# One mixed order for the K/V units and the own projection units, own tensors in h's region, compression weights loaded during the down layer

## The chip, the cores and the metric

The kernel runs on the 8 cores of one Trainium2 chip. Every core runs the same program on its own share of the tokens, and the time is that of the slowest core, in device microseconds (us). On a core, TensorE (PE) multiplies matrices out of SBUF into PSUM, VectorE (DVE), ScalarE (ACT) and GpSimd (POOL) do the rest, and SyncE (SP) issues most of the DMA. The engines run each its own instructions in order and meet at semaphores.

## The reference, cut to what matters

The program is one layer of a decoder for a prompt of 512 tokens and 8 samples of 4 tokens (the model has 1024 columns, 8 heads of 64, 2 K/V groups):

```
h = x + 1/2 * gate1 * SwiGLU1(mod1(RMSNorm(x)))
u = mod2(RMSNorm(h))
q, three K/V sets, branch gates, conv (h, B, C), merge gates gA, gB = u W_in
A = NSA(compressed + selected + window keys, per-head branch gates) W_nsa_out
Bc = (B * conv3(C * h)) W_conv_out
h = h + gate2 * ((sig(gA) * A + sig(gB) * Bc) W_out)
h = h + 1/2 * gate3 * SwiGLU2(mod3(RMSNorm(h)))
y = RMSNorm_final(h)
```

The compressed keys come from an MLP over blocks of 32 rows: `gelu(rows @ w1 + position term) @ w2`, over the cached rows of the sample and over the prompt's own K/V rows. The modulation (shift, scale, gate) is `SiLU(c) W_ada + b_ada`. Data are float32. A weight is split into a high part and a remainder (both fp32r), and so is the activation; three matmuls (high by high, high by low, low by high) stand for one float32 matmul.

## The kernel before

Every core computes the first feed-forward layer (gate units, then the down layer) and the K/V rows for all 516 tokens of its pass (512 of the prompt and 4 of its sample), since each core needs every key; from there on it works on its own 64 prompt tokens and 4 sample tokens alone.

**Stages.** On core 3, the slowest: modulation and first norm to about 50 us; gate units to 297; down layer to 427; then the second norm (`norm(1)`), together with the compression of the cached rows (`cached_layer`, L2107, and `position_bias`, L2083); six K/V units (`kv_unit`, L2073, 48 matmuls of 258 columns each); then the *own units* (`own_unit`, L2217 to L2219, six matmuls of 512 columns each for one unit of 512 KB of weights) between which the attention is woven; from 608 on the second feed-forward layer's own units (gu0 to gu10, dn0, dn1).

**Landing places and splits.** The weights of the K/V and own units are called late loads. They land in 19 places (`PLACE`). SP issues the load of unit v in `late_load` (L694 to L714) as soon as the unit that held the place before is used. `OPENS` says from which unit on further places exist: ten at first, 13 from unit 20 on, 17 from unit 62, 19 from unit 68. A landed unit is split by ACT (`late_split`, L914: the high part) and DVE (`late_lo`, L1304: the remainder) some units ahead of its use; `LEADS` gives how many (3 to 7).

**Order.** A table `_plan` puts after each own unit the attention work of that point: S (scores of a job, L2307), T (turned probabilities), V (values), the samples' parts sA to sI, `gates`, `queries` (L2290), `conv_turn`, `m_turn` (L2227). Each is on PE and has a counterpart on DVE and ACT at the same place of the table. Eight PSUM banks serve them; a bank's `emptied` semaphore counts the copies out of it, and the next writer waits for it.

**Second norm.** PE sums the squares, turns the last modulation group (`ada_turn`, L1901) and spreads the root over the partitions (`norm_spread`, L1971). DVE multiplies (L1327 to L1332), ACT modulates (L939) and rounds to `uh` (L933), DVE subtracts for `ul` (L1353). The K/V units take `uh` and `ul` row by row. POOL does the samples' four columns (L782).

**Compression.** `w1` (2 x 1 MB) and `w2` are loaded on SP (L737 to L739) after the last unit of the down layer; `cached_layer` waits for them. The prompt's own blocks (`prompt_layer`) need the first two K/V units and come after the fifth.

**Bias tables.** POOL waits for `prep_ready` (its cue that the prompt's blocks are turned), then loads the position-bias tables (L818 to L827), adds the mask to the small one (L838, `bpc`) and to the large one (L841, `bp`, 128 x 2048). The scores of the first jobs wait for `bpc`, the later ones for `bp`.

Of the kernel before, what the change touches and what calls it, by code (L numbers as in the profile page):

```python
# [112 lines left out]
CHUNKS = []  # L113
V_END = N_KV


def _chunk(name, nk, cols, rows):
    global V_END
    n = 1 if name == "gn" else nk // KPU
    CHUNKS.append((name, nk, cols, rows, V_END, V_END + n - 1))  # L120
    V_END += n


_chunk("gn", KD, 3 * NH, NR)
for n_ in ("q", "cc", "ch", "cb", "mb0", "mb1", "ma0", "ma1"):
    _chunk(n_, KD, CHUNK, NR)
for n_ in ("co0", "no0", "co1", "no1"):
    _chunk(n_, KC, CHUNK, NO)
for n_ in ("out0a", "out1a", "out0b", "out1b"):
    _chunk(n_, KD // 2, CHUNK, NO)  # L130
for n_ in range(KF // 2):
    _chunk(f"gu{n_}", KD, CHUNK, NO)
for n_ in ("dn0", "dn1"):
    _chunk(n_, KF, CHUNK, NO)
CH = {c[0]: c for c in CHUNKS}
CHUNK_OF = {v: c for c in CHUNKS for v in range(c[4], c[5] + 1)}
# [3 lines left out]
LEADS = [(0, 3), (3, 4), (4, 5), (7, 6), (9, 7), (13, 6), (15, 5), (18, 4), (33, 3)]  # L140
# [10 lines left out]
OPENS = {20: range(10, 13), 62: range(13, 17), 68: range(17, 19)}  # L151
# [16 lines left out]
LOADS = [PLACE[:v].count(PLACE[v]) for v in range(V_END)]  # L168


def _plan():
# [5 lines left out]

    for c in CHUNKS:
        put(c[5], ("ev", c[0]))
# [8 lines left out]

    jobs = [(br, r) for br in range(3) for r in range(GQ)]
    v0 = CH["q"][5] + 2  # L190
# [7 lines left out]
    for x, name in ((3, "sA"), (4, "eA"), (5, "sB"), (6, "eB"), (7, "sC"), (9, "sD"), (11, "sE"), (13, "sK"), (15, "eE"),  # L198
                    (17, "sF"), (18, "aF"), (19, "sG"), (20, "cG"), (22, "sH"), (23, "cH"), (25, "sI")):
        put(v0 + x, (name,))  # L200
# [9 lines left out]
    for v in range(N_KV, V_END):  # L210
# [9 lines left out]
BANK = {}  # L220
_turn = {"gates": 2, "queries": 3, "conv_turn": 2, "conv": 3, "o_copy": 7, "o_turn": 6, "sA": 2, "sB": 3, "sC": 2,
# [3 lines left out]
def _bank(entry):  # L225
    kind = entry[0]
    if kind == "unit":
        c = CHUNK_OF[entry[1]]
        return CHUNKS.index(c) % 2 if entry[1] == c[4] and c[0] not in ("out0b", "out1b") else None
# [4 lines left out]
    if kind == "V":  # L234
        return 7 if entry[1] == 0 else None
    if kind in ("m_turn", "x_turn", "h_turn"):
        return 2 + entry[-1] % 2
    if kind == "o_copy":
        return None
# [3 lines left out]
USE, _n = {}, [0] * 8  # L243
for e_ in PLAN:
    b_ = _bank(e_)
    if b_ is not None:
        USE[e_] = (b_, _n[b_])
        _n[b_] += 1
USES = list(_n)
# [21 lines left out]
def build(nc, d):  # L271

    with ExitStack() as ctx:
# [7 lines left out]
        h = sb("h", [P, KD, T])  # L281
# [17 lines left out]
        base = -(-nc.sbuf_base // 64) * 64  # L299
        raw = nc.alloc_sbuf_tensor_at("raw", [P, RAWS, 8, P], F32, offset=base)  # L300
# [32 lines left out]
        raw_l = at("raw_l", 5 * SET, [P, 4, 1024])  # L333
        raw_l_lo = at("raw_l_lo", 5 * SET, [P, 4, 1024], F32R)
# [19 lines left out]
        o_bias = list(o_mix)  # L354
        bias_start = o_mix[0]
        w1 = place(o_mix, "w1", [P, 2, 16, P])
        w1_end = o_mix[0]

        bp = place(o_bias, "bp", [P, GQ, 512])
# [4 lines left out]
        assert o_bias[0] <= w1_end  # L364
# [13 lines left out]
        oh = place(o_att, "oh", [P, GQ, NO], F32R)  # L378
        ol = place(o_att, "ol", [P, GQ, NO], F32R)
        yh = place(o_att, "yh", [P, KC, NO], F32R)  # L380
        yl = place(o_att, "yl", [P, KC, NO], F32R)
        bwin = place(o_att, "bwin", [NH * SQ, WIN])
        st = place(o_att, "st", [NH * SQ, 20])
        assert o_att[0] <= o_work[0]

# [3 lines left out]
        qtok = place(o_own, "qtok", [NR, 512])  # L389
        qblk = place(o_own, "qblk", [P, GQ, P])  # L390
        qs = place(o_own, "qs", [P, NH, SQ])
        gtok = place(o_own, "gtok", [NR, 3 * NH])
        gq = place(o_own, "gq", [P, 3 * NH])
# [2114 lines left out]
```

## Time and profile before

| | us |
|---|---|
| median of 3 runs | 717.83 (717.12 to 720.06) |
| the profiled execution, its own time | 718.8 |
| its span on core 3, the slowest | 717.0 |
| spans of the other cores | 706.9 to 714.0 |
| TensorE busy on core 3 | 670.4 (94% of the span) |
| VectorE busy | 542.2 (76%) |
| ScalarE busy | 359.0 (50%) |
| GpSimd busy | 95.9 (13%) |
| moved by DMA | 146.26 MB, mean 204 GB/s |

The page comes from one profiled execution on the slowest core. A busy share is an average over stages with different limits, so it is read by stage: a row of the timeline has start, length, engine, line, operation, output from inputs, shapes and a count, and in brackets the idle time before it with what ended that. A row of a stretch has its length, then each engine's busy us with its count of instructions (PE, PE's weight loads, DVE, ACT, POOL), the clock granted to TensorE as a share of full speed, the busy share of the 16 DMA engines and GB/s. A DMA row ends with the median us from issue to landing.

### The profile page before, as it was taken

Reading aid. Unit: us, or ns where it says so; the run is one execution under the profiler, and the core shown is the slowest. Engines: PE = TensorE matmul, PEld = TensorE weight load, DVE = VectorE, ACT = ScalarE, POOL = GpSimd, SP = SyncE. Lnnn points to the kernel's source line nnn. Section 1 sums busy time; section 2 is a strip of 40 time slices with the busy share of each in tenths; the row PEclk is TensorE's granted clock in tenths of the full one; section 3 lists DMA queues with packets and bytes.
Section 4 is the critical chain, followed back from the end, with each engine's and each line's share of the span. In section 5 each row is a group of like instructions: output and inputs, shape, how many; then the busy total and the mean of one; then the engine's idle time right before and its main releaser. Section 6 shows DMA issues by size and latency. Waiting matters only on the chain.

```text
span 717.0 us, 12104 instructions; the slowest of 8 cores (706.9 to 717.0 us)
## 1 busy us (share of the span) xinstructions
PE 670.4 (94%) x4731; PEld 552.4 (77%) x4731; DVE 542.2 (76%) x868; ACT 359.0 (50%) x594; POOL 95.9 (13%) x104
## 2 busy tenths in 40 slices
PE   3859999999999999999999998899799999899996
PEld 0339988888899999999999997897446665566654
DVE  2446987777788999768688798256888669899985
ACT  2056555554455665621121218033567866787772
POOL 4243000000000000022112224616032000000000
PEclk9959999999999999999999998999799999899998
DMA  8963377877523333476767508248979999999990
GB/s 259 333 215 112 92 250 243 265 254 249 176 86 93 118 118 104 112 227 199 246 198 246 180 24 278 74 122 211 299 198 158 210 250 317 341 315 332 336 304 17
DMA packets 39072, 146.26 MB, mean 204 GB/s; under 512 B 5343, under 2 KB 5983, under 8 KB 35416
## 3 DMA queue, kind: packets, MB, share of 16 engines
q1 hardware_dynamic: 36592, 140.07, 63.3%
q0 software_dynamic: 1904, 4.89, 2.9%
q8 instruction: 38, 0.62, 0.4%
q10 hardware_dynamic: 520, 0.53, 0.3%
q14 instruction: 18, 0.15, 0.1%
HBM read 144.93 MB, written 1.07 MB: 204 GB/s over the span
## 4 chain that ended last, share of the span: by engine, by line
PE 79%; DVE 7%; DMA 6%; issue 3%; ACT 3%; SPq 0%; POOL 0%; DVEq 0%; ACTq 0%
PE PS L1980 28%; PE PS L1931 16%; PE PS L2217 7%; PE PS L2218 7%; PE PS L2219 6%; PE PS L2073 5%; DMA ada<-in_w_ada 4%; PE PS L1880 3%; PE PS L2107 1%; DMA raw<-in_w_dn 1%; DMA w<-in_w 1%; DVE raw_lo L1304 1%; DVE raw_l_lo L1304 1%; PE PS L2323 1%; PE PS L2307 1%
## 5 line engine op out<-in xcount | busy, mean ns | idle before, releaser
L1980 PE MATMUL PS<-X,wh 128*128 128x258 f32 x1120 | 204.6, 284 | 0.2 <-DVE wl L1370 0.2
L1980 PEld LDWEIGHTS PS<-X,wh 128*128 128x128 f32 x1120 | 173.2, 189 | 12.9 <-issue 7.9
L1980 PE MATMUL PS<-X,wl 128*128 128x258 f32 x560 | 158.2, 283 | 0.0
L1980 PEld LDWEIGHTS PS<-X,wl 128*128 128x128 f32 x560 | 105.7, 189 | 0.0
L894 ACT ACTIVATE wh<-raw 128x640 fp32r<-128x640 f32 (+2 forms) x34 | 27.7, 815 | 110.9 <-PE PS L1931 90.4
L1931 PE MATMUL PS<-hl,wh 128*128 128x258 f32 x352 | 71.1, 283 | 0.0
L959 ACT ACTIVATE wh<-S 128x512 fp32r<-128x512 f32 x80 | 50.3, 628 | 31.9 <-DVE S L1388 19.7
L1370 DVE TENSOR_TENSOR wl<-S,wh 128x512 fp32r<-128x512 f32 x80 | 55.0, 688 | 13.2 <-ACT wh L959 12.6
L774 POOL TENSOR_TENSOR sq<-h 128x516 f32<-128x516 f32 x11 | 15.0, 1364 | 342.2 <-DVE h L1364 332.4
L1931 PEld LDWEIGHTS PS<-hl,wh 128*128 128x128 f32 x352 | 54.6, 190 | 0.0
L1286 DVE TENSOR_TENSOR wl<-raw,wh 128x768 fp32r<-128x768 f32 (+2 forms) x35 | 32.8, 939 | 28.1 <-ACT wh L894 28.0
L1931 PE MATMUL PS<-X,wh 128*128 128x258 f32 x272 | 52.6, 284 | 0.3 <-DVE wl L1286 0.3
L959 ACT ACTIVATE wh<-raw 128x512 fp32r<-128x512 f32 x60 | 37.7, 628 | 28.2 <-PE PS L1980 28.2
L1931 PE MATMUL PS<-X,wl 128*128 128x258 f32 x240 | 48.4, 283 | 0.0
L1370 DVE TENSOR_TENSOR wl<-raw,wh 128x512 fp32r<-128x512 f32 x60 | 41.2, 688 | 6.5 <-ACT wh L959 6.1
L1269 DVE SCALAR_TENSOR_TENSOR acc_s<-ada_l,csil,acc_s 128x1024 f32<-128x1024 f32 x28 | 42.0, 1540 | 0.1
L1880 PE MATMUL PS<-ada,csil 128*32 128x512 f32 x192 | 29.4, 696 | 13.4 <-DMA page_rows<-in_page_rows 7.5
L1931 PEld LDWEIGHTS PS<-X,wh 128*128 128x128 f32 x272 | 41.1, 190 | 1.0 <-DVE wl L1286 0.6
L967 ACT ACTIVATE tmp<-PS 128x258 f32<-128x258 f32 x60 | 23.2, 387 | 30.2 <-PE PS L1980 29.9
L1931 PEld LDWEIGHTS PS<-X,wl 128*128 128x128 f32 x240 | 37.2, 189 | 0.0
L1388 DVE TENSOR_TENSOR S<-raw 128x512 f32<-128x512 f32 x40 | 27.4, 686 | 12.1 <-DMA raw<-in_w_gu 12.0
L1931 PE MATMUL PS<-h_ring,wh 128*128 128x258 f32 x112 | 22.7, 284 | 0.0
(554 smaller groups left out, 1476.2 us busy)
## 6 DMA issues: line engine op xcount, KB each, us to landing
ada<-in_w_ada SPq DMA_DIRECT2D x24, 1024.0 KB, 8.0
raw<-in_w_gu SPq DMA_DIRECT2D x44, 512.0 KB, 5.4
raw_l<-in_w_late SPq DMA_DIRECT2D x32, 512.0 KB, 10.9
raw<-in_w_late SPq DMA_DIRECT2D x31, 512.0 KB
ada_l<-in_w_ada SPq DMA_DIRECT2D x24, 512.0 KB, 5.1
raw_e<-in_w_late SPq DMA_DIRECT2D x16, 512.0 KB, 12.5
raw_h<-in_w_late SPq DMA_DIRECT2D x14, 512.0 KB, 10.6
raw_b<-in_w_late SPq DMA_DIRECT2D x14, 512.0 KB, 11.0
```

Source lines behind the costliest of these rows:

```text
L894: e.activation(wh[:, u % SPLITS, 0:n, :], raw[:, u % RAWS, 0:n, :], ACT.Copy).then_inc(hi_ready, 1)
L959: ins = e.activation(half_slot(wh, ug, q), operand(ug, i, j), ACT.Copy)
L1269: ins = e.scalar_tensor_tensor(out=o, in0=w, scalar=scalar, in1=o, op0=ALU.mult, op1=ALU.add)
L1286: e.tensor_tensor(wl[:, u % SPLITS, 0:n, :], raw[:, u % RAWS, 0:n, :], f(wh[:, u % SPLITS, 0:n, :]), ALU.subtract).then_inc(lo_ready, 1)
L1370: ins = e.tensor_tensor(half_slot(wl, ug, q), operand(ug, i, j), f(half_slot(wh, ug, q)), ALU.subtract)
L1880: ins = mm(PS[32 * q:32 * q + 32, ADA_BANK[g], 0:n], csil[:, k, :], w[:, n * q:n * q + n], start=(k == 0), stop=(k == KD - 1), skip_group_ ...
L1931: ins = mm(o[:, a, :], w[:, u % SPLITS, k, :], x(k0 + k, a), start=(first and k == 0 and w is wh and x is xh), stop=(last and k == n - 1 a ...
L1980: ins = mm(triple(i, PASS_BANK[j]), w[:, k, :], X[:, s, which, k, :], start=(j in (A11, A12, S1) and k == 0 and w is wh_ and which == 0), ...
L2073: ins = mm(o[:, a, :], w[:, k, :], x[:, k, HT * a:HT * a + HT], start=(k == 0 and w is wh_ and x is uh2), stop=(k == KD - 1 and w is wl_))
L2217: mm(o, xh[:, k0 + k, 0:rows], wh_[:, x, :], start=(k0 + k == 0), stop=False)
L2218: mm(o, xl[:, k0 + k, 0:rows], wh_[:, x, :], start=False, stop=False)
L2219: ins = mm(o, xh[:, k0 + k, 0:rows], wl_[:, x, :], start=False, stop=(k == nk - 1 and name not in ("out0a", "out1a")))
```

## The change

- **Mixed order.** The K/V units stand in one list with the own units: kv0, gn, q0, q1, kv1, q2, q3, kv2, cc0 to cc2, kv3, cc3, ch0 to ch3, cb0, kv4, cb1 to cb3, mb0 (0, 1), kv5 and the rest. The parts of the compression that stood between and behind the K/V units are entries of the same table. The order of the four chunks behind the attention is co0, co1, no0, no1 (before co0, no0, co1, no1). The number of units is the same.
- **Banks.** K/V units write banks 4 and 5 (the last two banks 2 and 3) and are copied out in two copies of 258 columns instead of one of 516; the cached rows' layer writes bank 7.
- **Compression weights.** w1 is loaded in the down layer, in the slots where the first four late loads stood, and these come after the down layer. `cached_layer` is in two halves, one ahead of and one behind `norm_spread`.
- **h's region.** The own tensors (queries, gates, conv) lie in the memory of h, which ends with the second norm; POOL copies the own part of h to `ho` first.
- **Places.** Ten landing places at first, the eleventh from unit 24, 13 from unit 58, then as before. The jobs begin at place 14 of the table, the samples' parts at 17 (before both 12).
- **POOL.** The window rows' loads, two memsets and a small load stand ahead of the wait for `prep_ready`.

```diff
-LEADS = [(0, 3), (3, 4), (4, 5), (7, 6), (9, 7), (13, 6), (15, 5), (18, 4), (33, 3)]
+LEADS = [(0, 3), (1, 4), (2, 5), (3, 6), (20, 5), (26, 4), (33, 3)]
...
+KV_AT = {0: 0, 1: 4, 2: 7, 3: 11, 4: 18, 5: 24}
...
-OPENS = {20: range(10, 13), 62: range(13, 17), 68: range(17, 19)}
+OPENS = {24: range(10, 11), 58: range(11, 13), 62: range(13, 17), 68: range(17, 19)}
...
+JOBS_AT, SAMPLE_AT = 14, 17
...
+    put(KV_AT[0], ("position_total",))
+    put(KV_AT[1] - 1, ("cached_blocks",))
+    put(KV_AT[1], ("chunk_rows",))
+    put(KV_AT[2], ("prompt_layer",))
+    put(KV_AT[2] + 1, ("prompt_turn",))
+    put(KV_AT[2] + 3, ("prompt_blocks",))
+    put(KV_AT[3] + 1, ("values", 0))
+    put(KV_AT[5] + 1, ("values", 1))
+    put(KV_AT[5] + 1, ("tails",))
...
-                if u >= 8 and u % 4 == 2 and u < 24:
-                    late_load((u - 8) // 4)
-
-            e.wait_ge(unit_used, U_END)
-            e.dma_start(w1[:, 0, :, :], d["w1"][:, 0]).then_inc(w1_first_in, 16)
-            e.dma_start(w1[:, 1, :, :], d["w1"][:, 1]).then_inc(comp_in, 16)
-            e.dma_start(w2[:, :, :], d["w2"]).then_inc(comp_in, 16)
-            for v in range(4, V_END):
+                if u == 10:
+                    e.dma_start(w1[:, 0, :, :], d["w1"][:, 0]).then_inc(w1_first_in, 16)
+                elif u == 20:
+                    e.dma_start(w1[:, 1, :, :], d["w1"][:, 1]).then_inc(comp_in, 16)
+
+            for v in range(V_END):
                 late_load(v)
+                if v == 3:
+                    e.dma_start(w2[:, :, :], d["w2"]).then_inc(w2_in, 16)
...
+            e.wait_ge(ssum_ready, 2)
+            e.tensor_copy(ho[:, :, :], h[:, :, OWN0:T]).then_inc(own_kept, 1)
...
-            for j in range(N_KV):
-                kv_unit(j)
-                if j == 2:
-                    position_total()
-                elif j == 4:
-                    prompt_layer()
-                    cached_blocks()
-            turn_values(0)
-            prompt_turn()
-            turn_tails()
-            prompt_blocks()
+            ada_sum(G_NORM)
+            norm_sum(1)
+            ada_turn(G_NORM)
+            cached_layer((0,))
+            norm_spread(1)
+            cached_layer((1,))
+            position_bias()
```

**The first place: TensorE between the down layer and the first K/V unit.** The rows are of TensorE's queue; `part` is the last modulation group, `rinv` the root, `ch` the cached rows, w with a number is w1 and, with `vec`, w1 by the position term. Before:

```order
L1901 MATMUL PS<-cst,part 128x128 [waits ada_copied,part_copied]
L1901 MATMUL PS<-cst,part 128x128
L1971 MATMUL PS<-rinv,ones 128x258 [waits diag_ready] x2
L2107 MATMUL PS<-ch,w_74 128x128 [waits bias_in,ms_ready,ch_in]
L2107 MATMUL PS<-ch,w_74 128x128 x15
L2107 MATMUL PS<-ch,w_74 128x128 [waits comp_in]
L2107 MATMUL PS<-ch,w_74 128x128 x15
L2083 MATMUL PS<-w_74,vec 32x128 [waits pad_zero]
L2083 MATMUL PS<-w_74,vec 32x128 x31
L2073 MATMUL PS<-uh_66,wh_l 128x258 [waits u_lo,l_lo]
```

Now:

```order
L1971 MATMUL PS<-cst,part 128x128 [waits ada_copied,part_copied]
L1971 MATMUL PS<-cst,part 128x128
L2178 MATMUL PS<-ch,w_75 128x128 [waits bias_in,ch_in]
L2178 MATMUL PS<-ch,w_75 128x128 x15
L2041 MATMUL PS<-rinv,ones 128x258 [waits diag_ready] x2
L2178 MATMUL PS<-ch,w_75 128x128 [waits comp_in,ch_in]
L2178 MATMUL PS<-ch,w_75 128x128 x15
L2155 MATMUL PS<-w_75,vec 32x128 [waits pad_zero]
L2155 MATMUL PS<-w_75,vec 32x128 x31
L2145 MATMUL PS<-uh_65,wh_l 128x258 [waits ms_ready,u_lo,ada_copied,l_lo]
```

Half of the layer over the cached rows stands ahead of the spreading of the root (`diag_ready`), half behind it.

**The second place: TensorE behind the first K/V unit.** Before, the second K/V unit (weights wl_l) follows the first at once:

```order
L2073 MATMUL PS<-uh_66,wh_l 128x258 x2
L2073 MATMUL PS<-ul_67,wh_l 128x258 x2
L2073 MATMUL PS<-uh_66,raw_l_lo 128x258 x2
L2073 MATMUL PS<-uh_66,wl_l 128x258 [waits kv_copied,l_lo]
L2073 MATMUL PS<-uh_66,wl_l 128x258
```

Now the gates' and two query units stand there; these rows are the end of them (`gtok` the gates turned, `hid` the compressed rows' hidden layer) and the first matmul of the second K/V unit, which waits for two banks:

```order
L2355 MATMUL PS<-gtok,cst 128x24 [waits bank0_emptied]
L2356 MATMUL PS<-gtok,cst 32x24
L2266 MATMUL PS<-wl_l,uoh 70x512 [waits l_lo]
L2267 MATMUL PS<-wl_l,uol 70x512
L2268 MATMUL PS<-raw_l_lo,uoh 70x512
L2188 MATMUL PS<-hid,w_135 64x63 [waits w2_in,hid_ready]
L2188 MATMUL PS<-hid,w_135 64x63
L2190 MATMUL PS<-w_135,hid 63x64 x2
L2145 MATMUL PS<-uh_65,wh 128x258 [waits bank5_emptied,bank4_emptied,l_lo]
```

The gates stood behind all six K/V units and `cached_blocks` (L2188 now) behind the fifth; both are now between the first and the second.

**The third place: TensorE ahead of the output projection.** `oh` and `ol` are the attention's outputs, `mtok` the merged rows, `mh` the same turned and rounded. Before, two units stand between the turn of `mtok` and the first unit that takes `mh`:

```order
L2227 MATMUL PS<-cst,mtok 128x68 [waits m_tok,bank2_emptied]
L2227 MATMUL PS<-cst,mtok 128x68 x3
L2217 MATMUL PS<-wh,oh 68x512 [waits bank3_emptied,l_lo,bank6_emptied,bank0_emptied]
L2218 MATMUL PS<-wh,ol 68x512
L2219 MATMUL PS<-raw_lo,oh 68x512
L2217 MATMUL PS<-wl,oh 68x512 [waits l_lo]
L2218 MATMUL PS<-wl,ol 68x512
L2219 MATMUL PS<-raw_c_lo,oh 68x512
L2217 MATMUL PS<-wl,mh 68x512 [waits bank2_emptied,l_lo,bank1_emptied]
```

Now none does:

```order
L2266 MATMUL PS<-wh,oh 68x512 [waits bank3_emptied,l_lo,bank6_emptied,bank0_emptied]
L2267 MATMUL PS<-wh,ol 68x512
L2268 MATMUL PS<-raw_l_lo,oh 68x512
L2266 MATMUL PS<-wl,oh 68x512 [waits l_lo]
L2267 MATMUL PS<-wl,ol 68x512
L2268 MATMUL PS<-raw_c_lo,oh 68x512
L2276 MATMUL PS<-cst,mtok 128x68 [waits m_tok,bank2_emptied]
L2276 MATMUL PS<-cst,mtok 128x68 x3
L2266 MATMUL PS<-wl,mh 68x512 [waits bank2_emptied,l_lo,bank1_emptied]
```

The turn stands directly ahead of the unit that takes its result.

## Rows read from the trace of the kernel before

**Rows 1.** The page: busy time by engine, and the granted clock in 40 slices.

```profile
PE 670.4 (94%) x4731; PEld 552.4 (77%) x4731; DVE 542.2 (76%) x868; ACT 359.0 (50%) x594; POOL 95.9 (13%) x104
...
PEclk9959999999999999999999998999799999899998
```

**Rows 2.** Stretches of 10 and 1 us, each engine's busy time and instructions, clock, DMA.

```profile
core 3: us, PE busy (x) PEld busy (x) DVE busy (x) ACT busy (x) POOL busy (x), PEclk, DMA share, GB/s
430.00:440.00 10.00, 7.80 (x40) 6.81 (x40) 8.14 (x16) 7.05 (x12) 2.63 (x6) 0.66 0.97 287
...
436.00:437.00 1.00, 1.00 (x7) 1.00 (x7) 0.96 (x3) 1.00 (x2) 0.74 (x2) 0.50 0.83 222
441.00:442.00 1.00, 1.00 (x12) 1.00 (x10) 0.96 (x3) 1.00 (x3) 0.52 (x1) 1.00 0.97 294
500.00:510.00 10.00, 4.88 (x23) 2.73 (x21) 9.85 (x16) 4.88 (x5) 1.76 (x3) 0.73 0.99 299
```

**Rows 3.** Timeline from the down layer's end through the first K/V unit.

```profile
427.45 0.33 SPq L737 DMA_DIRECT2D w<-in_w  x1
...
433.65 0.41 DVE L1327 TENSOR_TENSOR tmp<-h,PS 128x258 f32<-128x258 f32 x1
...
434.90 9.72 PE L2107 MATMUL PS<-ch,w 128*128 128x128 f32 x64 [1.09 <-DMA w<-in_w]
...
444.08 1.36 DVE L1353 TENSOR_TENSOR ul<-sg,uh 128x516 fp32r<-128x516 f32 x2 [0.53 <-ACT uh L933]
...
447.39 0.51 PE L2073 MATMUL PS<-uh,wh_l 128*128 128x258 f32 x2
...
456.00 0.40 PE L2073 MATMUL PS<-uh,wh_l 128*128 128x258 f32 x2
```

**Rows 4.** TensorE's waits from 424 to 456: us in total, times, longest.

```profile
PE PS L2073 <- issue: 1.6, 3, 0.7
...
PE PS L2107 <- DMA w<-in_w: 1.1, 1, 1.1
```

**Rows 5.** TensorE: second K/V unit's end; two own matmuls at full clock.

```profile
461.76 0.40 PE L2073 MATMUL PS<-uh,wl_l 128*128 128x258 f32 x2
...
640.20 0.39 PE L2218 MATMUL PS<-wh_l,u2l 128*68 128x512 f32 x1
640.43 0.39 PE L2219 MATMUL PS<-raw_e_lo,u2h 128*68 128x512 f32 x1
```

**Rows 6.** Timeline 483 to 515, VectorE, GpSimd and TensorE.

```profile
483.85 1.35 POOL L818 DMA_DIRECT2D bp<-scr_F  x2 [15.65 <-PE PS L2128]
...
494.82 6.96 DVE L1304 TENSOR_TENSOR raw_l_lo<-raw_l,wh 128x1024 fp32r<-128x1024 f32 x2 [1.28 <-ACT wh L914]
...
495.19 5.50 POOL L841 TENSOR_TENSOR bp<-bp,bmask 128x2048 f32<-128x2048 f32 x1
...
502.96 1.11 PE L2290 MATMUL PS<-cst,qtok 68*128 68x68 f32 x8 [1.41 <-ACT qtok L1102]
...
509.75 0.63 PE L2307 MATMUL PS<-kcp,qblk 128*128 128x31 f32 x2 [3.71 <-DVE qs L1772]
...
515.11 0.39 PE L2219 MATMUL PS<-raw_e_lo,uoh 128*70 128x512 f32 x1
```

**Rows 7.** One line's subtractions: ns min/median/max, first and last start.

```profile
L1304 DVE TENSOR_TENSOR raw_l_lo<-raw_l,wh x8: 1209/1221/5648, 494.8 to 687.7; 128x1024 fp32r<-128x1024 f32 x8
```

**Rows 8.** A table load of ScalarE; TensorE's first no0 matmul.

```profile
469.45 1.28 ACT L1070 ACT_TABLE_LOAD   x1
...
586.37 0.42 PE L2217 MATMUL PS<-wh_l,oh 128*68 128x512 f32 x1 [1.25 <-issue]
```

**Rows 9.** DMA issues from 538 to 550, and two stretches of the tail.

```profile
raw_l<-in_w_late SPq DMA_DIRECT2D x4, 512.0 KB, 12.6
...
600.00:695.00 95.00, 90.86 (x417) 55.24 (x416) 84.05 (x105) 71.28 (x94) 0.00 (x0) 0.96 1.00 329
695.00:700.00 5.00, 5.00 (x23) 2.94 (x22) 4.90 (x8) 5.00 (x6) 0.00 (x0) 1.00 0.56 227
```

More of the change, by code:

```diff
@@ L176, in put @@
         after.setdefault(v, []).extend(entries)
+    for j in range(N_KV):
+        put(KV_AT[j], ("kvev", j))
     for c in CHUNKS:
@@ L217 @@
 assert max(PLAN.index(("sI",)), PLAN.index(("o_turn",))) < PLAN.index(("unit", CH["no0"][4]))
-BANK = {}
-_turn = {"gates": 2, "queries": 3, "conv_turn": 2, "conv": 3, "o_copy": 7, "o_turn": 6, "sA": 2, "sB": 3, "sC": 2,
+_turn = {"gates": 2, "queries": 3, "conv_turn": 2, "conv": 3, "tails": 2, "o_turn": 6, "sA": 2, "sB": 3, "sC": 2,
          "sD": 3, "sE": 2, "sG": 3, "sH": 2, "sI": 3, "norm2": 2}
@@ L235, in _bank @@
         return 7 if entry[1] == 0 else None
+    if kind == "values":
+        return 2 + entry[1]
     if kind in ("m_turn", "x_turn", "h_turn"):
         return 2 + entry[-1] % 2
-    if kind == "o_copy":
-        return None
     return _turn.get(kind)
-USE, _n = {}, [0] * 8
+KV_BANK = [4, 4, 4, 4, 2, 2]
+USE, FILL, _n, _f = {}, {}, [0] * 8, [0] * 8
 for e_ in PLAN:
+    if e_[0] == "unit" and e_[1] in AT_KV:
+        j_ = AT_KV[e_[1]]
+        for a_ in range(2):
+            USE["kv", j_, a_] = (KV_BANK[j_] + a_, _n[KV_BANK[j_] + a_])
+            _n[KV_BANK[j_] + a_] += 1
+        continue
     b_ = _bank(e_)
@@ L248 @@
         _n[b_] += 1
+        if e_[0] not in ("unit", "V"):
+            FILL[e_] = (b_, _f[b_])
+            _f[b_] += 1
 USES = list(_n)
@@ L1164, in _ @@
                     rows, cols = (NCP, P) if JOBS[j][0] == 0 else (P, 512)
-                    e.wait_ge(filled[bank], use + 1)
+                    e.wait_ge(*filled_by(("T", j)))
                     if j >= 2:
@@ L1670, in sample @@
                 if bank is not None:
-                    e.wait_ge(filled[bank], use + 1)
+                    e.wait_ge(*filled_by((kind,)))
                 if kind == "sA":
@@ L1765, in _ @@
                 elif kind == "queries":
-                    e.wait_ge(filled[bank], use + 1)
+                    e.wait_ge(*filled_by(entry))
                     e.wait_ge(zeroed, 1)
@@ L1823, in _ @@
                         late_lo(v)
-                    e.wait_ge(filled[bank], use + 1)
+                    e.wait_ge(*filled_by(entry))
                     inv_rms(0)
@@ L2209, in own_unit @@
                 for x in range(per):
-                    k = per * (v - first) + x
+                    k = per * UNITS[v][1] + x
                     if name[0:3] == "out" and k == 0:
@@ L2320, in _ @@
                     e.wait_ge(*took(("T", j)))
+                    if br and r == 0:
+                        e.wait_ge(*took(("values", br - 1)))
                     rows, n = (NCP, 1) if br == 0 else (P, 4)
```

376 lines of the change are left out of this document (212 added, 164 removed).

## The prediction

> **What bounds the kernel now.** I read the page first. TensorE is busy 94% of the span and the clock digits are 9 nearly everywhere, with an 8 and a 7 where the K/V work and the first attention jobs lie [rows 1]. So a change can only win what TensorE loses in stretches, and the number of matmuls is the same after it. Next I took stretches of 10 us to find the losses: 430 to 440 has TensorE busy 7.8 of 10 us at a clock of 0.66, and 500 to 510 has it busy 4.9 us at 0.73 [rows 2]. These two are the places that the change touches; the timeline says what each costs.
>
> *First loss.* The load of w1 is issued at 427.45, behind the last unit of the down layer, and the layer over the cached rows starts at 434.90, released by that DMA [rows 3, 4]. The clock has meanwhile fallen: in the microsecond from 436 seven matmuls ran at 0.50 (the lower level, 1.2 GHz), in that from 441 twelve ran at 1.00 [rows 2]. The 64 matmuls therefore took 9.72 us; at twelve per us they need 5.3. They end at 444.62, the first K/V unit starts at 447.39 and the second at 456.00, so the first took 8.61 us where the second took 461.76 − 456.00 = 5.76 [rows 3, 5]. Of the 2.85 us too many, 1.6 are waits that the profile calls issue [rows 4]. The second norm's vector work is no limit before: its first product starts at 433.65 and its last subtraction ends at 444.08 + 1.36 = 445.44 [rows 3].
>
> *Second loss.* From 502.96 − 1.41 = 501.55 to 515.11 are 13.56 us [rows 6]. In them stand 17 own matmuls, which at full clock start 0.23 us apart [rows 5] and need 3.9, the queries' turn with 1.11, and four small score matmuls with about 0.5. That is 5.5 us of work, so 8 us are lost. The named waits are 1.4 for qtok and 3.7 for qs, the rest is the low clock that follows. The cause is earlier: two of VectorE's remainders begun at 494.82 took 6.96 us together, one of them 5.65 where the median is 1.22 [rows 6, 7], and beside them GpSimd's mask addition runs from 495.19 for 5.50 us. Everything queued behind on VectorE (values, gates, more remainders, the queries' copy) came that much late.
>
> The Trainium skill, SBUF — State Buffer, section "SBUF: two separate sides", says that VectorE with two SBUF inputs and GpSimd reading SBUF exclude each other for a whole instruction. The trace agrees: 5.65 us against 1.22. By that rule a GpSimd addition that is moved among vector work does the harm again, and the new copy into `ho`, which meets the norm's subtractions, does some as well; it speaks against this change.
>
> **The change, part by part.**
>
> *w1 in the down layer.* The same bytes go after the down layer as before (2 MB of w1 out, four late loads in), and w1 arrives while TensorE is busy. The first half of the cached layer then follows the last modulation turn at about 431.2 with a warm clock: 32 matmuls at twelve per us, 2.7 us, to 434. The root's spreading comes behind it (first place of the order), so the norm's products start at about 434.7 and not 433.65. The vector chain of 445.44 − 433.65 = 11.8 us is unchanged in length, plus 0 to 0.7 us for the `ho` copy, so it ends at 446.5 to 447.2. I take 447.2. The second half (2.7 us) and the position term (447.39 − 444.62 = 2.8) lie under it. The first K/V unit takes u row by row, so its last six matmuls (0.72) follow the last subtraction: 448 at best, 8 us before 456.00. Two bounds on the worse side: with the clock at 0.50 in the cached layer's second half and the K/V unit (double, 11.5 us from 440.6) it ends at 452; with the same 2.9 us of issue waits, 451. Both together leave a gain of 1. Between 1 and 8 I take **6.5**, nearer the top, because the DMA wait that cooled the clock is gone.
>
> *The bias tables and jobs.* The prompt's blocks are turned behind the third K/V unit and the first cc unit. From 448 on that is two K/V units (11.5), five own units (1.39 each, so 7) and some 6 for the gates, the compression's layer and the waits below, so POOL's cue comes near 472 to 474 and not at 483.85. The addition begins 495.19 − 483.85 = 11.3 us behind it [rows 6] and lies from about 485 to 490, while TensorE is at the fourth K/V unit. K/V units need one remainder for 5.76 us of matmuls where own units need one (1.22) per 1.39 (6 x 0.23), so here VectorE has slack to lose 4.4 us. I take the second loss as removed: **+8**.
>
> *New waits on TensorE.* (a) The gates come right behind the first query unit; they need ScalarE's copy of gtok, which now queues behind a table load of 1.28 us [rows 8], the gelu and two splits: 0 to 3, I take 1.5. Behind the waiting gates stand the two query units and all that follows. (b) The second compressed score waits for bank 4 or 5, whose scores cannot be consumed before `bpc` is masked: 0 to 4, I take 2. (c) `conv_turn` now stands directly ahead of the last K/V unit, which waits for banks 2 and 3 (their copies, the conv product): 0 to 3, I take 2.3 with the wait of the turn itself. (d) `m_turn` stands directly ahead of the unit that takes its result (third place): copy and remainder, 0.4 and 0.4 us of work in two engines with their queues, 0.8 to 2, I take 1.5. (e) Behind the attention no0 waits for the last turn and sI together; before this was 1.25 idle [rows 8], I take 0.5 more. Sum 7.8, bounds 2 to 12. The clock may fall in one of them; this is in the upper bounds.
>
> *K/V copies in two halves.* Two VectorE instructions for one, six times, on an engine busy 76%; they lie under matmuls, 0 to 0.5 us on the path. I take 0.
>
> *Places.* Eleven instead of 13 for units 24 to 57. When the stores of K/V rows go out, a load takes 12.6 us to land [rows 9]. A place must be refilled and split about five units ahead of use, so 11 places leave six units of cover; with attention work in between a unit takes some 2.4 us, 14.4 us of cover against 12.6. Hidden, with little left. I take 0, bounds 0 to 4. The tail is bound by TensorE (5.00 of 5 us at DMA 0.56 between 695 and 700 [rows 9]), and two loads more in its burst are 1.05 MB, 3.2 us at the 329 GB/s of 600 to 695 [rows 9], which its last five us leave open: 0 to 1.5, I take 0.
>
> *Sum.* −6.5 − 8 + 7.8 = −6.7; I add −0.8 for the clock, which sits at 0.66 and 0.73 in two stretches that no longer stall. From 718.8 for the profiled execution this gives 711.3. That execution lies 1.0 above the median of 717.83, so the median becomes **710**.
>
> **The rivals.**
>
> *The front gain does not come (0.11).* The vector chain, not the DMA, then sets the start of the K/V units, and low clock with issue waits fills the time to 455. For it: these waits are there now and the profile names no releaser. Against: on the way to 434 TensorE has no gap left. Gain 1 + 0.2: 717.
>
> *The lock comes back in the mixed stretch (0.12).* The addition meets remainders that own units need at once. The 5.65 − 1.22 = 4.4 us that it costs one remainder is lost on TensorE, with the clock behind it, about 5. Gain 6.7 + 0.8 − 5 = 2.5: 715. Against it: K/V units around it need few remainders. The rule of the Trainium skill, SBUF — State Buffer, quoted above would make this of the change, the `ho` copy aside.
>
> *No new waits (0.10).* The counterparts on ACT and DVE are early enough, as they are for nearly all entries now. Gain 6.5 + 8 + 0.8 less 0.5: 703.
>
> *The places bound the attention stretch (0.09), slower.* If a load takes longer than the 14.4 us of cover, each reuse of the ring loses the difference. Units 24 to 57 go round eleven places about three times, and with stalled splits the clock falls too. It decides from a landing of 14.4 us on; to eat the gain of 7.5 us it must be 17 us in all three rounds. At 19 us: 3 x 4.6 = 13.8, with 2 for the clock: 718 + 8 = 726. Against: 12.6 is the worst stretch, and fewer loads in flight land sooner.
>
> **How the numbers follow.** My forecast has 0.58, for 706 to 714. A measurement of this kernel tells about 0.5%, 3.6 us, from no change: faster is below 714.2, slower above 721.4. Faster is the forecast, the rival without waits, and a third of the lock rival: 0.72. Same is the front rival and the rest of the lock rival: 0.19. Slower is the rival on the places: 0.09. For the range, 717 takes in both rivals of no change at their middle and 703 the low one's upper half; about 0.18 is left out (0.09 above by the places, 0.04 above by the front, 0.05 below).
>
> **What would show it.** Right: the cached layer's matmuls start near 431 with no wait for w1, twelve per us in its first half; the second own chunk begins near 448 to 450; no VectorE instruction over 5 us with a TensorE wait behind it; the clock above 0.9 between 500 and 520; TensorE waits by name of 1 to 2 us at the gates, the second score, the last K/V unit and `m_turn`. Wrong: 0.50 in the clock between 435 and 450, TensorE waiting for remainders or landed loads between units 24 and 57, or a new queue on ScalarE that makes gtok, qtok or the probabilities late by more than 3 us.

## The result: slower, 729.25 us

The changed kernel took 729.25 us (median of 4 runs, 727.6 to 731.03) against 718.94 for the kernel before; the ratio is 1.0142, with a 95% interval of 1.0098 to 1.0187. The forecast was 710, with a range to 717. Most later batches ran on chips where some or most cores were granted a clock of about 0.93. A core's span is then some 15 us longer in the kernel before (726.0 against 710.9) and some 10 us in the changed one (729.5 against 718.9), and in the repeat of the changed kernel the ratio was 1.0019; so the experiments below are compared by a second number as well. It is called **the gap**: the median span of all cores with a clock over 0.95, over all timed executions, minus the same for the kernel before in the same batch (14 to 101 cores a side, where nothing else is said; the one kernel measured twice agrees to 2 us, so a difference of less than 2 us tells little). For the changed kernel the gap is +9.8 in the first measurement (722.3 against 712.5 in the profiled execution of before) and +8.0 in the repeat (718.9 against 710.9). A third number, from the profiled execution alone, is the time from the down layer's last matmul to the end of the core, median of the cores over 0.955: 286.0 before, 296.0 changed, 295.0 in its repeat.

The profiled execution of the changed kernel has a span of 725.5 us on core 7, the slowest; what follows is read there, against core 3 of the kernel before where nothing else is said. The page's rows for busy time and clock, to be held against [rows 1]:

```profile
PE 672.0 (93%) x4731; PEld 553.7 (76%) x4731; DVE 542.1 (75%) x874; ACT 360.0 (50%) x594; POOL 97.5 (13%) x105
...
PEclk9969999999999999999999999999899999899998
```

TensorE's work is the same (672.0 against 670.4 us); the span is longer, so the loss is idle time and low clock. Stretches of 10 us, then of 1 us, on core 7 (columns as before):

```profile
430.00:440.00 10.00, 10.00 (x119) 9.77 (x121) 6.88 (x14) 5.40 (x8) 2.09 (x5) 0.92 0.89 256
440.00:450.00 10.00, 8.27 (x83) 7.44 (x76) 9.44 (x15) 9.23 (x18) 7.20 (x8) 1.00 0.73 218
500.00:510.00 10.00, 7.60 (x56) 6.88 (x56) 8.66 (x20) 6.71 (x12) 4.39 (x1) 1.00 0.89 328
510.00:520.00 10.00, 7.87 (x32) 4.75 (x33) 7.44 (x25) 3.54 (x9) 4.87 (x8) 0.66 0.32 84
600.00:610.00 10.00, 8.84 (x35) 5.31 (x36) 6.38 (x8) 5.02 (x7) 0.00 (x0) 0.83 0.92 287
695.00:700.00 5.00, 5.00 (x23) 2.99 (x22) 5.00 (x6) 2.96 (x4) 0.00 (x0) 1.00 1.02 410
430.00:431.00 1.00, 1.00 (x7) 1.00 (x6) 0.81 (x4) 0.30 (x1) 0.00 (x0) 0.50 0.27 40
433.00:434.00 1.00, 1.00 (x11) 1.00 (x10) 0.01 (x1) 0.00 (x0) 0.00 (x0) 1.00 1.03 320
```

The stall at 500 to 510 of [rows 2] has shrunk at its place (7.60 us busy against 4.88), but 440 to 450, 510 to 520 and 600 to 610 now lose 1.2 to 2.1 us each, the last two with the clock at 0.66 and 0.83. Where the time goes is told by TensorE's waits on core 7, from 420 to the end (total, times, longest):

```profile
PE PS L2276 <- DVE kT L1637: 4.4, 1, 4.4
PE PS L2266 <- issue: 2.9, 1, 2.9
PE PS L2210 <- DVE prow L1658: 2.5, 1, 2.5
PE PS L2266 <- DVE ml L1872: 2.5, 1, 2.5
PE PS L2145 <- DVE conv_a L1853: 2.3, 1, 2.3
...
PE PS L2379 <- DVE stp L1702: 1.5, 1, 1.5
PE PS L2266 <- DVE ol L1779: 1.4, 1, 1.4
PE PS L2355 <- ACT gtok L1153: 1.3, 1, 1.3
PE PS L2163 <- ACT part L1124: 1.2, 1, 1.2
```

Of these only the one called issue has a counterpart of its size before (2.8, beside norm2). The waits of [rows 4] for w1 and issue are gone, and so are those for qs and qtok [rows 6]; eight others, 17.1 us together, stand in their place. Five of them (kT, ml, conv_a, ol, part) are on all eight cores; prow is on four, gtok and stp on three each.

**The front.** The end of the down layer on core 3 before:

```profile
427.02 0.40 PE L1931 MATMUL PS<-X,wl 128*128 128x258 f32 x2
```

Timeline of core 7 in the changed kernel:

```profile
424.80 0.40 PE L2001 MATMUL PS<-X,wl 128*128 128x258 f32 x2
...
429.39 4.80 PE L2178 MATMUL PS<-ch,w 128*128 128x128 f32 x32
...
434.03 1.04 PE L2041 MATMUL PS<-rinv,ones 128*128 128x258 f32 x4
434.67 0.42 DVE L1386 TENSOR_TENSOR tmp<-h,PS 128x258 f32<-128x258 f32 x1 [1.66 <-PE PS L2041]
...
434.91 3.73 PE L2178 MATMUL PS<-ch,w 128*128 128x128 f32 x32
...
440.45 0.51 PE L2145 MATMUL PS<-uh,wh_l 128*128 128x258 f32 x2
...
445.22 1.30 DVE L1413 TENSOR_TENSOR ul<-sg,uh 128x516 fp32r<-128x516 f32 x2
```

No DMA wait stands ahead of the cached rows' layer now, as forecast. But the clock was at 0.50 in the microsecond from 430 all the same, behind the norm's twenty matmuls of one column (426.3 to 429.1), and the first half took 4.80 us. Two things are in this. The forecast of 2.7 us counted twelve matmuls in a microsecond, but the count of a stretch takes in those that only reach into it: the second half ran at full clock and took 3.73 us for the same 32. The rest, 1.07 us, is the low clock. Core 6 shows the half without it; its clock stayed at 1.00 behind the same twenty matmuls:

```profile
429.43 3.74 PE L2178 MATMUL PS<-ch,w 128*128 128x128 f32 x32
...
430.00:431.00 1.00, 1.00 (x12) 1.00 (x11) 0.97 (x5) 0.00 (x0) 0.00 (x0) 1.00 0.90 313
```

In the kernel before, the clock was down too before TensorE waited for w1. That wait began at 434.90 − 1.09 = 433.81 [rows 3], and core 3 has for the microsecond from 433:

```profile
433.00:434.00 1.00, 0.81 (x3) 0.08 (x1) 1.00 (x3) 0.00 (x0) 0.00 (x0) 0.50 1.15 328
```

The root's spreading stands behind the first half. The norm's first product starts 434.67 − 425.20 = 9.47 us behind the down layer; before it was 433.65 − 427.42 = 6.23 [rows 3], and 6.2 to 6.4 on every core. On core 6 it is 8.3 at full clock, so some 2.1 of the 3.2 us come from the half standing ahead, and the rest from the low clock. From there the chain to the last subtraction kept its length (11.85 us against 11.79), the copy into ho included; it ends at 445.22 + 1.30 = 446.52, 21.3 us behind the down layer, before 18.0. So the vector chain now sets the end of the first K/V unit. That unit's last matmul comes 22.2 us behind the down layer (median of the cores; 20.9 on core 6), before 23.8, but 28.5 on core 3, from whose rows the forecast was made.

**The middle.** Timeline of core 7 around the first jobs and the conv part:

```profile
471.57 3.67 PE L2201 MATMUL PS<-w,chp 128*64 128x256 f32 x32
...
482.44 1.38 POOL L888 DMA_DIRECT2D bp<-scr_F  x2 [3.49 <-issue]
...
499.21 0.50 POOL L901 TENSOR_TENSOR bpc<-bp,bmask 128x124 f32<-128x124 f32 x1 [13.14 <-DMA bnew<-scr_F]
499.79 4.61 POOL L904 TENSOR_TENSOR bp<-bp,bmask 128x2048 f32<-128x2048 f32 x1
...
501.33 4.15 DVE L1363 TENSOR_TENSOR raw_l_lo<-raw_l,wh 128x1024 fp32r<-128x1024 f32 x1 [1.08 <-ACT wh L976]
...
511.65 0.75 DVE L1637 COPY kT<-PS 128x258 f32<-128x258 f32 x2
...
512.13 0.73 PE L2276 MATMUL PS<-cst,chtok 70*128 70x70 f32 x4 [4.42 <-DVE kT L1637]
...
530.65 0.77 PE L2145 MATMUL PS<-uh,wh_l 128*128 128x258 f32 x2 [2.33 <-DVE conv_a L1853]
...
601.16 0.42 PE L2266 MATMUL PS<-wl,mh 128*68 128x512 f32 x1 [2.50 <-DVE ml L1872]
```

GpSimd's mask addition comes at 499.79, not at 485 to 490. The prompt's layer, whose end is GpSimd's cue in the code, ended at 471.57 + 3.67 = 475.24, near the forecast of 472 to 474. But the tables were issued only from 482.4 to 486, and GpSimd then waited 13.1 us for the last of them to land; from cue to addition were 24.6 us, where the forecast carried over 11.3. One of VectorE's remainders, begun while the addition ran, took 4.15 us (1.22 elsewhere; 3.5 to 5.3 us on the eight cores) and ended at 505.48, 1.08 us behind the addition. This is the exclusion that the Trainium skill, SBUF — State Buffer, section "SBUF: two separate sides", tells of, and it came back with the addition. Behind it the two halves of the kT copy are made at 511.65, and only then may conv_turn take bank 2: 4.42 us of idle TensorE. The last K/V unit waits 2.33 us for the conv product. The tail is unchanged: TensorE is busy 5.00 of 5 us from 695 on, as in [rows 9].

### The profile page after: what moved, and what is told of

Its sections match the earlier page's. It is cut to its first block, busy times and chain, and to the rows that moved or that the text cites. A ratio compares the mean times of both kernels' runs of the same rounds, so it can differ in the third digit from the quotient of the medians.

```text
span 725.5 us, 12123 instructions; the slowest of 8 cores (716.3 to 725.5 us)
## 1 busy us (share of the span) xinstructions
PE 672.0 (93%) x4731; PEld 553.7 (76%) x4731; DVE 542.1 (75%) x874; ACT 360.0 (50%) x594; POOL 97.5 (13%) x105
## 3 DMA queue, kind: packets, MB, share of 16 engines
HBM read 144.93 MB, written 1.07 MB: 201 GB/s over the span
## 4 chain that ended last, share of the span: by engine, by line
PE 79%; DVE 6%; DMA 5%; issue 4%; POOL 3%; ACT 2%; SPq 0%; DVEq 0%; ACTq 0%; POOLq 0%
PE PS L2050 28%; PE PS L2001 17%; PE PS L2266 7%; PE PS L2267 7%; PE PS L2268 7%; DMA ada<-in_w_ada 4%; PE PS L1950 3%; PE PS L2145 2%; PE PS L2017 2%; DVE acc_s L1328 2%; POOL kc L870 1%; DMA raw_l<-in_w_late 1%; POOL vcache L870 1%; PE PS L2397 1%; PE PS L2379 1%
```

## The experiments

Each is the changed kernel with one edit, where nothing else is said. Theory A: the new time is waits that stand directly in TensorE's order, behind queues on VectorE and ScalarE. Rival B: the landing places and loads bound the stretch. Theory C: GpSimd's one long addition, by holding VectorE, makes the stalls. Gains are the gap's distance from the +8.0 of the repeat.

### The changed kernel again

> The changed kernel itself once more, beside the experiments. The ratio to the kernel before was 1.0142 and 296 us from the down layer's end; both should come again (1.010 to 1.018; 295 to 297 on cores at a clock over 0.955), or else the experiments are to be read against the new value.

Ratio 1.0019 (0.9988 to 1.0049) on a chip with many cores at 0.93; gap +8.0, 295.0 us from the down layer's end on its cores over 0.955. The loss is there where the clock is near full, and is +3.5 us between cores at 0.93 (729.5 against 726.0). On the profiled execution's four cores at 0.93 TensorE's wait for kT is 0.5 to 2.3 us, where those over 0.955 have 3.5 to 4.4: part of the waits is covered there.

### m_turn one unit earlier

```diff
-        put(CH[f"no{n}"][5] + 2, ("m_turn", n))
+        put(CH[f"no{n}"][5] + 1 + n, ("m_turn", n))
```

> The changed kernel with one edit: the turn of mtok for the first output half stands one unit earlier (between the two units of no1 instead of behind them). Theory A (the new time is waits that stand directly in TensorE's order): the 2.5 us wait for ml and the 0.9 us of low clock behind it go, so 729.2 becomes about 726 (ratio to the kernel before 1.010). Rival B (landing places and loads bound the stretch, waits only show where it idles): the time comes back at the next unit and the kernel stays at 728 to 730.

Ratio 1.0062 (1.0032 to 1.0091); gap +5.0, so 3.0 us gained. No wait for ml is left. Theory A holds for this wait, with the low clock behind it.

### The conv part: both edits, then each alone

```diff
-KV_AT = {0: 0, 1: 4, 2: 7, 3: 11, 4: 18, 5: 24}
+KV_AT = {0: 0, 1: 4, 2: 7, 3: 11, 4: 18, 5: 26}
...
-    put(CH["ch"][5] + 2, ("conv_turn",))
+    put(CH["ch"][5] + 3, ("conv_turn",))
```

> The changed kernel with the two waits around the conv part taken away: conv_turn stands one unit later (not directly behind the fifth K/V unit, whose bank it takes) and the last K/V unit two units later (not directly behind the conv product, whose bank it takes). Theory A: the 4.4 us wait for the kT copy shrinks to 3 or less and the 2.3 us wait for conv_a goes; from the down layer's end to the core's end 296 becomes 292 (cores at a clock over 0.955). Rival: VectorE's queue as a whole is late here (it holds the kT copy behind the jobs and remainders), so the same wait stands one unit later: 295 to 296.

Ratio 0.9983 (0.9933 to 1.0033); gap +1.7, so 6.3 us gained: the largest piece of the loss. On none of its cores does TensorE wait for kT or conv_a.

> The changed kernel with conv_turn one unit later alone. If the wait for the kT copy (4.4 us, with low clock behind it) is the larger piece, the gap to the kernel before (8 us, median of the cores at a clock over 0.95) falls by 4 to 5. If VectorE is as late one unit further on, it falls by 1.4 or less.

Ratio 1.0061 (1.0014 to 1.0108); gap +6.1: 1.9 us. The wait for kT is 0.2 to 1.5 us on the cores over 0.955, that for conv_a is still 2.3.

> The changed kernel with the last K/V unit two units later alone. Its wait of 2.3 us goes, so the gap falls by 2. If the last K/V unit's place also decides when values and tails come, it may fall by less: 0 to 1.

Ratio 1.0031 (1.0005 to 1.0058); gap +6.2: 1.8 us. By the gap both together win more than the sum (6.3 against 3.7), but each number is good to some 2 us, and the time from the down layer's end speaks the other way: 291.4 for the first (four cores) and 289.9 for the second (two cores) are 3.6 and 5.1 less than the 295.0 of the repeat. That the two gains do more than add is not shown.

### One landing place fewer

```diff
-OPENS = {24: range(10, 11), 58: range(11, 13), 62: range(13, 17), 68: range(17, 19)}
+OPENS = {58: range(10, 13), 62: range(13, 17), 68: range(17, 19)}
```

> The changed kernel with one landing place fewer for units 24 to 57 (ten; all three of the next group open at 58). The prediction's slower rival says that the eleven places bound the attention stretch. If they do, ten cost about 28/11 more us per round and the time rises by 4 us or more against the changed kernel (over 300 from the down layer's end). If they don't, it stays at 295 to 297.

Gap +7.8 (only 8 cores of it over 0.95), ratio 1.012 (1.0046 to 1.0194). Against +8.0 nothing is lost that these cores can tell, where the slower rival would have 4 us or more: the places don't bound the stretch. The waits on core 4 are the changed kernel's:

```profile
PE PS L2276 <- DVE kT L1637: 4.4, 1, 4.4
...
PE PS L2266 <- DVE ml L1872: 2.5, 1, 2.5
PE PS L2145 <- DVE conv_a L1853: 2.3, 1, 2.3
```

### The mask addition in four instructions, in both kernels

```diff
-            e.tensor_tensor(bp[:, :, :], bp[:, :, :], bmask[:, 0:512].unsqueeze(1).broadcast_to([P, GQ, 512]), ALU.add
-                            ).then_inc(masked, 1)
+            for r in range(GQ):
+                ins = e.tensor_tensor(bp[:, r, :], bp[:, r, :], bmask[:, 0:512], ALU.add)
+            ins.then_inc(masked, 1)
```

In the kernel before:

> The kernel before with one edit: GpSimd's addition of the mask to the large bias table is four instructions of 512 columns instead of one of 2048. Theory C (the stall of 8 us at the first jobs is VectorE held for 5.65 us by that one addition): each hold is at most 1.4 us, VectorE's queue moves on between, and the kernel takes 712 to 715. Rival: the queue of work behind the queries (values, gates, remainders) is what is late, the hold only adds up to the same total: 717 to 719.

Median 729.97 beside 731.25, gap −2.1. On core 6 the wait for qs fell from 4.6 to 3.1:

```profile
PE PS L2307 <- DVE qs L1772: 4.6, 1, 4.6
...
PE PS L2308 <- DVE qs L1773: 3.1, 1, 3.1
```

As a median of the cores it fell from 4.2 to 2.8 and the wait for qtok from 1.0 to 0. The four additions took, on core 6 (ns, shortest, median and longest):

```profile
L842 POOL TENSOR_TENSOR bp<-bp,bmask x4: 1297/2240/2288, 485.4 to 491.1; 128x512 f32<-128x512 f32 x4
```

They end 7.94 us after the first began, where one instruction took 5.50 [rows 6]. So the split wins 2 us of the old stall. It does not take the addition away: two of VectorE's remainders beside it still took 4.31 us together, against 2.35 right behind it, so how much of the stall the addition makes in all stays open. ScalarE waited 0.5, 1.3 and 1.4 us for landed weights there, and VectorE's remainders and the queries' copy queued behind, so the addition, which the prediction named as the cause, is not alone in it.

In the changed kernel:

> The changed kernel with the mask addition in four instructions and nothing else. If the addition's hold of VectorE (4.15 to 5.3 us) is what makes the kT copy late behind the fifth K/V unit, most of the 4.4 us wait goes: 291 to 292 from the down layer's end, against 295 to 296. If the queue of jobs and remainders does it by itself: 294 to 296.

Median 730.85 beside 723.1, gap +6.7, so 1.3 us gained, and none by the time from the down layer's end (296.1): the less of the two outcomes. The wait for kT is 2.7 us as a median of the cores, from 4.2; on two cores the wait for the second score is 2.4 and 5.4, from 0 to 1.5.

### position_total one unit later

```diff
-    put(KV_AT[0], ("position_total",))
+    put(KV_AT[0] + 1, ("position_total",))
```

> The changed kernel with position_total behind the gates' unit and not directly behind the first K/V unit. The wait of 1.2 us for part goes, but gelu and gates come later on ScalarE: 0 to 1.3 us less, 294 to 296. Rival: a change of more than 2 us, which would mean that this early point shifts the whole mixed stretch.

Ratio 1.0124 (1.0096 to 1.0153), gap +8.3: nothing. The wait for part did not go. It is longer at the new place, and one for uol has come, on core 2:

```profile
PE PS L2163 <- ACT part L1124: 1.9, 1, 1.9
...
PE PS L2266 <- DVE uol L1631: 1.0, 1, 1.0
```

### The mixed order repaired

m_turn, both conv edits, the addition in four, and position_total moved:

> The changed kernel with its mixed order kept and every wait that was found moved apart: m_turn one unit earlier, conv_turn one later, the last K/V unit two later, position_total behind the gates' unit, the mask addition in four instructions. Theory A: 296 less 2.7 (m_turn), 3 to 4 (conv), 1 (position), 1 (addition) is 287 to 288 from the down layer's end, ratio about 1.003. Rival: VectorE and ScalarE are the bound of the mixed stretch, so waits come back elsewhere: 291 or more.

Ratio 0.9893 (0.9798 to 0.9987), gap −3.0, 284.0 us from the down layer's end against 286.0 before. Without the move of position_total:

> The repaired mixed order (m_turn earlier, conv_turn later, last K/V unit later, mask addition in four) with position_total left where the change put it. The kernel with that one moved too took 284.0 from the down layer's end. The first two own units lost 2.1 us there; if that is the move's price this one takes 283 to 284, otherwise 285.

Ratio 0.9958 (0.9934 to 0.9982), gap −2.9, 285.5 us. The three repairs turn +8.0 into −3, 11 us, where their single gains add to 3.0 + 6.3 + 1.3 = 10.6.

### The mixed order undone

All six K/V units first, with the compression's entries behind them and the banks 4 and 2 in turn:

```diff
-KV_AT = {0: 0, 1: 4, 2: 7, 3: 11, 4: 18, 5: 24}
+KV_AT = {0: 0, 1: 1, 2: 2, 3: 3, 4: 4, 5: 5}
...
-KV_BANK = [4, 4, 4, 4, 2, 2]
+KV_BANK = [4, 2, 4, 2, 4, 2]
```

> The changed kernel with the mixed order undone: all six K/V units first, with the compression's parts behind the second to sixth as before; places, banks of the own work, chunk order, the jobs' places and the front part stay changed. Theory A: the waits at position_total, gates, the prompt's turn, conv_turn and the last K/V unit (1.2, 1.3, 0 to 2.5, 4.4, 2.3) go and the old stall of about 8 us at the first jobs returns, shorter since the jobs begin two units later: 720 to 724. Rival B (places): no change, 727 to 731.

Ratio 0.9997 (0.9964 to 1.0029), gap −1.3. So the mixed order as it was built costs 9.3 us against the K/V units in one row, with everything else of the change in place. With m_turn one unit earlier too:

> The changed kernel with the K/V units first again and m_turn one unit earlier. Both undone parts were measured alone (284 us from the down layer's end instead of 296, and 293). Theory A: both add, 281 to 282, and the ratio to the kernel before is 0.990 to 0.996. Rival: the wait behind m_turn was already covered here by something that is late anyway: ratio 0.998 to 1.002.

Ratio **0.9924** (0.9898 to 0.995), gap −4.2, 280.6 us from the down layer's end. This beats both kernels; m_turn is worth 2.9 us here, as in the changed kernel. Its largest waits from 420 to 620, on core 0:

```profile
PE PS L2266 <- issue: 2.9, 1, 2.9
PE PS L2384 <- ACT pTp L1226: 1.6, 1, 1.6
PE PS L2266 <- DVE ol L1779: 1.4, 1, 1.4
PE PS L2307 <- ACT ss L1217: 1.0, 1, 1.0
```

The 4.4, 2.5 and 2.3 us waits are gone, and the waits for qs and qtok have not come back, on any core. So it does not need the mixed order to take them away; which of the other parts does (the jobs begin two units later here too) was not tested. With the addition in four:

> The K/V units first, m_turn one unit earlier and the mask addition in four instructions. Theory C (GpSimd's long addition holds VectorE where the jobs begin) gives 1 to 2 us as in the kernel before (286.0 to 284.4): 279 to 279.5, ratio 0.990. Rival: with K/V units first and the jobs two units later the hold is covered, as the trace of that kernel has no loss over 2 us there: 280.6, no change.

Median 724.77 beside 730.75, gap −4.8: 0.6 us from the kernel without it, which is no difference that can be told. The repaired mixed order, at −2.9 and −3.0, is not better than this one either. A milder mix, with m_turn and the addition as in the repaired kernels and the compression's entries moved with the units:

```diff
-KV_AT = {0: 0, 1: 4, 2: 7, 3: 11, 4: 18, 5: 24}
+KV_AT = {0: 0, 1: 1, 2: 2, 3: 6, 4: 11, 5: 20}
```

> A milder mix: three K/V units first, then the others behind own units 2, 4 and 8 (units 6, 11 and 20), the bias tables' cue thus earlier than in either kernel; m_turn, position_total and the mask addition as in the best mixed version. If the mixed order has a gain of its own (loads flow during the K/V units) that was only hidden by waits, this gives 278 to 280 from the down layer's end. Rival: an own unit between K/V units brings a wait each time whatever the order: 282 to 285.

Median 740.1 beside 730.75, gap +6.2: worse than the rival said. TensorE waits on all cores at two K/V units that follow own units; on core 2:

```profile
PE PS L2146 <- DVE kT L1638: 2.9, 1, 2.9
...
PE PS L2146 <- DVE raw_e_lo L1364: 2.3, 1, 2.3
```

### The front undone, in order alone and wholly

```diff
-                if u == 10:
-                    e.dma_start(w1[:, 0, :, :], d["w1"][:, 0]).then_inc(w1_first_in, 16)
-                elif u == 20:
-                    e.dma_start(w1[:, 1, :, :], d["w1"][:, 1]).then_inc(comp_in, 16)
+            e.wait_ge(unit_used, U_END)
+            e.dma_start(w1[:, 0, :, :], d["w1"][:, 0]).then_inc(w1_first_in, 16)
+            e.dma_start(w1[:, 1, :, :], d["w1"][:, 1]).then_inc(comp_in, 16)
             for v in range(V_END):
                 late_load(v)
...
+            norm_spread(1)
             cached_layer((0,))
-            norm_spread(1)
             cached_layer((1,))
```

> The changed kernel with the front part undone: w1 is loaded behind the down layer again, ahead of the late loads, and the layer over the cached rows stands in one piece behind the spreading of the root. The prediction's term says that this part is worth 6.5 us, so 736. What the cores' traces show (the first K/V unit's last matmul came 23.8 us behind the down layer before and 22.2 now, median of the cores) says 1.6 us, so 731. Rival: it is worth nothing or hurts, since the first own units now need their weights sooner: 729 or less.

Ratio 1.0102 (1.0056 to 1.0148), gap +10.7 (4 cores only). The same edit in the kernel with the K/V units first and m_turn earlier:

> The kernel with the K/V units first and m_turn one unit earlier (280.6 us from the down layer's end), with the front part undone too (w1 loaded behind the down layer, the cached rows' layer in one piece). The prediction's term of 6.5 us would give 287. The median core's own loss ahead of the second K/V unit (23.8 against 22.2 us behind the down layer's end) gives 282. Rival: w1 then also delays the first landed units, so more than the 1.6: 283 to 284.

Ratio 0.9979 (0.9942 to 1.0015), gap −1.1 against −4.2. In both, 2 MB more are loaded behind the down layer than in any other kernel here. With the old places as well, so that the first four late loads come in the down layer:

> K/V units first and m_turn one unit earlier, with the front wholly as in the kernel before: the first four late loads in the down layer, w1 behind it, the old places, the cached rows' layer in one piece. Against the same kernel with the new front (280.6 us from the down layer's end, ratio 0.9924): theory A, the front part is worth what the median core's trace shows, 1.6 us: 282.2. Rival 1, the prediction's 6.5 us: 287. Rival 2, the 3 to 4 us of the kernel in which only the order was undone: 284.

Median 724.53 beside 723.1, gap −1.3. By the gap the front part is worth 4.2 − 1.3 = 2.9 us. By the time from the down layer's end, in which the expectation was written, it is 285.9 − 280.6 = 5.3 us (four cores each, on two chips), and the first K/V unit's last matmul comes 25.9 us behind the down layer against 22.3, 3.6 us later (median of eight cores). So theory A's 1.6 is too little, the forecast's 6.5 is not reached by any of the three, and between 3 and 5.5 us the runs don't decide.

## Why the prediction was wrong, step by step

By the forecast's terms, with what the runs measured:

| term | forecast | measured |
|---|---|---|
| the front | −6.5 | −3 to −5.5 |
| m_turn | +1.5 | +3.0 |
| conv_turn and last K/V unit | +2.3 | +6.3 |
| the mask addition in one piece, in the mixed stretch | 0 | 0 to +1.3 |
| old stall removed, gates, score, no0, clock | −8 + 4 − 0.8 = −4.8 | 0 to +4, the rest of +8.0 |
| sum | −7.5 | +8.0 |

Three terms failed. Of the 8 us for the stall at the first jobs no run shows more than 2.1. The new waits were to cost 7.8 us, and two of them alone cost 9.3: the conv part 6.3 for 2.3, m_turn 3.0 for 1.5. The front gave 3 to 5.5 us for 6.5.

- **The front.** The first half "with a warm clock", 2.7 us, failed twice: 32 of these matmuls need 3.73 us at full clock, since the forecast read twelve per microsecond where 0.112 us from start to start make nine, and the clock was low besides, so 4.80. It was low in the kernel before too ahead of the wait for w1, so "the DMA wait that cooled the clock" had the order of the two wrong. And the half that was put ahead of the spreading holds the vector chain back by 3.2 us, 2.1 of them at full clock; the forecast gave it 1. The baseline was off as well: the slowest core's first K/V unit took 2.85 us longer than the unit does on most cores.
- **The second loss.** That the waits at the first jobs would go came true, and that this was worth 8 us did not. With the K/V units first, the new front and m_turn repaired, what is gained beyond the front is 1.3 us by the gap and none by the time from the down layer's end, though the waits for qs and qtok are gone there too. The step that put the addition at 485 to 490, clear of the own units, failed by the landing of the tables (13.1 us waited). Splitting the addition won 2 us in the kernel before, not 8. The other work in the stall, by the trace, is ScalarE and VectorE working in order behind landing weights; no run takes it away by itself. In the mixed order these same queues were late at other places: part, gtok, prow, the second score.
- **The new waits.** All those that were named appeared, (a) at 1.2 to 1.3 on three cores and hardly on the others, for 1.5, (b) at 0 to 1.5 by core for 2, (e) at 1.4 for no0 against 1.25 before. (c) failed in size: conv_turn alone waited 4.4 us for a copy that stood behind jobs and remainders on VectorE, and I had priced the copy, not its queue. (d) too: 2.5 us, because ml stood behind xtok and mtok and two remainders. Not foreseen were part (1.2) and prow (1.0 to 2.5 on four cores).
- **The lock rival** (0.12) was half right. The remainder of 4.15 us came, and ended 6 us ahead of the kT copy, but splitting the addition won at most 1.3 us, and the time of 715 was not met.
- **The slower rival** (0.09) had the sign and not the mechanism: with ten places in place of eleven nothing is lost that can be told.
- **Places and tail at 0** were right, the places with less reason than was given: 12.6 us was not the worst landing. In the same stretch a load into raw_e took 14.0 us and in the next 14.4, as long as the cover that was reckoned.

What stays open: what the front is worth between 3 and 5.5 us, what took the old waits for qs and qtok away where the K/V units come first, and what the small waits of the mixed stretch cost one by one. The move of the own tensors into h's region and GpSimd's new order of loads were not undone by themselves.

## What to carry to other kernels

A wait for a copy out of a bank is as long as the queue in front of that copy on its engine; price the queue at that place of the new order, not the copy. An entry that takes a result or a bank directly behind its producer was a stall at each of the three places that were moved here, and at m_turn one unit of distance was worth 3 us, in two kernels. A piece of work that fills a gap must not stand ahead of the chain that the gap was waiting for: at full clock it held the chain back by 2.1 us here, at the low clock by 3.2. Take the length of a row of matmuls from their starts, not from the count of a stretch. Take a baseline for a gain from all cores, not from the slowest alone.

## What was not expected of the hardware

- On seven of eight cores the granted clock fell to 0.50 behind the down layer, for 3 us or more, on a TensorE that on core 7 never idled for more than half a microsecond but ran twenty matmuls of one column. On core 6 it stayed at 1.00 behind the same instructions, so these alone do not settle it, and what does is not shown.
- Four additions of 512 columns beside a busy VectorE took 7.94 us where one of 2048 took 5.50 in the kernel before and 4.61 in the changed one, and VectorE's instructions beside them were also longer (4.31 us for two remainders, 2.35 elsewhere): here the split let VectorE in, at GpSimd's cost.
- On cores at a clock of 0.93 the same change costs 3.5 us where it costs 8 to 10 at 0.97: the waits are shorter there, so a schedule tuned on such cores can lose elsewhere.
